# Sums of squares on TensorE: seven tiles added on GpSimd before one float32 product, against fp32r products of each tile's high and low part

### What does this kernel compute?

```python
def rmsnorm_2(x, g):
    xf = x.astype(jnp.float32)
    y = xf * lax.rsqrt(jnp.mean(xf * xf, axis=-1, keepdims=True) + EPS)
    return (y * g.astype(jnp.float32)).astype(x.dtype)
...
    for i in range(DEPTH_2):
        h = rmsnorm_2(x, norm_mix[i])
        ...
        x = x + jnp.concatenate([o_mix, o_mem], axis=-1) @ w_out[i]
        x = x + conv_ffn(rmsnorm_2(x, norm_ffn[i]), ffn_w_up[i], ffn_conv_w[i], ffn_conv_b[i],
                         ffn_w_down[i])
```

### What does the change do?

For the three norms the tile in which GpSimd added seven squares goes. Instead each of the squares 0 to 6 is split as it comes: ScalarE copies it into an fp32r tile (the high part), GpSimd subtracts that from the square (the low part), and TensorE multiplies both parts by an fp32r copy of the ones, adding into the PSUM bank of the sums. These pairs of products stand behind the output or down projection's tiles (pair m - 1 behind tile m; in the output projection pair 0 stands in the middle of tile 2). The square of tile 7 is multiplied in float32 by the ones as before, behind the second step of the norm's first product. One pair of part tiles serves each norm, and the bank of the sums is taken earlier.

```diff
--- before.py
+++ after.py
@@ -503,6 +503,7 @@
 
 def dve_init(e, q, K):
     q.wait_ge(*K.at("ones"))
+    e.tensor_copy(K.onesr[:], K.ones[:]).then_inc(*K.dve.up("onesr"))
     q.wait_ge(*K.at("blk"))
     e.tensor_copy(K.blkr[:], K.blk[:]).then_inc(*K.dve.up("blkr"))
     yield
@@ -1829,10 +1830,12 @@
 
 
 
-def act_square(e, q, K, s, k):
+def act_square(e, q, K, s, k, parts=None):
     t = K.tmp.take(q, ("sq", s, k))
     q.wait_ge(*K.at(("x", s, k)))
     e.activation(t[:], K.xT[:, k, :], ACT.Square).then_inc(*K.act.up(("sq", s, k)))
+    if parts is not None and k < 7:
+        act_part(e, q, K, parts, ("sq", s, k))
 
 
 def act_part(e, q, K, parts, name):
@@ -1855,34 +1858,11 @@
     e.matmul(o, w[:], lo[:], start=False, stop=stop).then_inc(*K.pe.up(made, frees=[(name, "parts")]))
 
 
-def pool_sum(e, q, K, s, k):
-
-
-    t = K.sum7[s]
-    if k == 0:
-        return
-    q.wait_ge(*K.at(("sq", s, k - 1)))
+def pe_sum_whole(e, q, K, s, k):
+    q.wait_ge(*K.at("ones"))
     q.wait_ge(*K.at(("sq", s, k)))
-    if k == 1:
-        for event in K.sum7_after[s]:
-            q.wait_ge(*K.at(event))
-    else:
-        q.wait_ge(*K.at(("sq sum", s, k - 1)))
-    e.tensor_tensor(t[:], K.tmp["sq", s, 0][:] if k == 1 else t[:], K.tmp["sq", s, k][:], ADD).then_inc(
-        *K.pool.up(("sq sum", s, k), frees=[("sq", s, n) for n in ((0, 1) if k == 1 else (k,))]))
-
-
-def pe_sum_seven(e, q, K, s):
-    K.STAT.take(q, ("stat", s))
-    q.wait_ge(*K.at("ones"))
-    q.wait_ge(*K.at(("sq sum", s, 6)))
-    e.matmul(K.bank(("stat", s))[:], K.ones[:], K.sum7[s][:], start=True, stop=False).then_inc(*K.pe.up(("sum", s, 6)))
-
-
-def pe_sum_last(e, q, K, s):
-    q.wait_ge(*K.at(("sq", s, 7)))
-    e.matmul(K.bank(("stat", s))[:], K.ones[:], K.tmp["sq", s, 7][:], start=False, stop=True).then_inc(
-        *K.pe.up(("sum", s, 7), frees=[("sq", s, 7)]))
+    e.matmul(K.bank(("stat", s))[:], K.ones[:], K.tmp["sq", s, k][:], start=k == 0, stop=k == 7).then_inc(
+        *K.pe.up(("sum", s, k), frees=[("sq", s, k)]))
 
 
 PAIRS = {1: [("up0", 0), ("up0", 22)], 2: [("mm", 0), ("mm", 1)], 3: [("up1", 0), ("up1", 22)]}
@@ -1919,8 +1899,7 @@
             q.wait_ge(*K.at((x.gen, "lo", k)))
             z = mm3(e, o[:], hi[:, k, :], lo[:, k, :], x.hi[:, k, :], x.lo[:, k, :], k == 0, k == 7)
             if n == 0 and k == 1:
-                pe_sum_seven(e, q, K, s)
-                pe_sum_last(e, q, K, s)
+                pe_sum_whole(e, q, K, s, 7)
         z.then_inc(*K.pe.up(key, K.used(i)))
         yield
 
@@ -2249,6 +2228,7 @@
 
 def pe_out(e, q, K, l):
     x = Parts(f"o{l}", K.hhi, K.hlo)
+    s = 1 + 2 * l
     early = [k for k in range(8) if k != LATE]
 
     def begin(m):
@@ -2263,6 +2243,11 @@
         if last:
             z.then_inc(*K.pe.up((f"wo{l}", m), K.used(i)))
 
+    def sums(m):
+        if m == 0:
+            K.STAT.take(q, ("stat", s))
+        pe_sum_parts(e, q, K, K.sqo[l], ("sq", s, m), K.bank(("stat", s))[:], K.onesr, m == 0, False, ("sum", s, m))
+
     K.RA.go_on_at(0)
     t0 = begin(0)
     products(t0, early, first=True)
@@ -2274,7 +2259,11 @@
     yield
     for m in range(2, 8):
         t = begin(m)
-        products(t, range(8), first=True, last=True)
+        products(t, range(4), first=True)
+        if m == 2:
+            sums(0)
+        products(t, range(4, 8), last=True)
+        sums(m - 1)
         yield
 
 
@@ -2286,7 +2275,7 @@
 def act_out(e, q, K, l):
     for ms in out_steps():
         for m in ms:
-            act_square(e, q, K, 1 + 2 * l, m)
+            act_square(e, q, K, 1 + 2 * l, m, K.sqo[l])
             act_scaled(e, q, K, 1 + 2 * l, m)
         yield
 
@@ -2308,7 +2297,7 @@
     for ms in out_steps():
         for m in ms:
             if m < 7:
-                pool_sum(e, q, K, 1 + 2 * l, m)
+                pool_part(e, q, K, K.sqo[l], ("sq", 1 + 2 * l, m))
         yield
 
 
@@ -2329,6 +2318,8 @@
                 pe_fm(e, q, K, (up, 22 + ch), x, 8, T)
             yield
         yield
+        if hv == 1 and l == 0:
+            K.STAT.take(q, ("stat", 2))
         for m in range(8):
             i, hi, lo = K.chunk(q, down, hv, m)
             b = K.RA.take(q, (down, hv, m))
@@ -2337,6 +2328,8 @@
                 q.wait_ge(*K.at(("alo", l, hv, k)))
                 z = mm3(e, b[:], hi[:, k, :], lo[:, k, :], ahi[:, k, :], alo[:, k, :], k == 0, k == 10)
             z.then_inc(*K.pe.up((down, hv, m), K.used(i)))
+            if hv == 1 and l == 0 and m:
+                pe_sum_parts(e, q, K, K.sqf, ("sq", 2, m - 1), K.bank(("stat", 2))[:], K.onesr, m == 1, False, ("sum", 2, m - 1))
             if hv == 1 and l == 1 and m:
                 pe_put(e, q, K, m - 1)
             yield
@@ -2398,7 +2391,7 @@
         yield
         for m in range(8):
             if hv == 1 and l == 0:
-                act_square(e, q, K, 2, m)
+                act_square(e, q, K, 2, m, K.sqf)
                 act_scaled(e, q, K, 2, m)
             if hv == 1 and l == 1 and m:
                 put(m - 1)
@@ -2488,7 +2481,7 @@
         yield
         for m in range(8):
             if hv == 1 and l == 0 and m < 7:
-                pool_sum(e, q, K, 2, m)
+                pool_part(e, q, K, K.sqf, ("sq", 2, m))
             yield
 
 
@@ -3084,7 +3077,7 @@
     K.ident, K.identb, K.maskb = sb("ident", [P, P]), sb("identb", [P, P], BF16), sb("maskb", [P, P], BF16)
     K.zerob = sb("zerob", [P, P], BF16)
     K.ones, K.blk = sb("ones", [P, P]), sb("blk", [P, P])
-    K.blkr = sb("blkr", [P, P], F32R)
+    K.onesr, K.blkr = sb("onesr", [P, P], F32R), sb("blkr", [P, P], F32R)
     K.epsc, K.vc, K.small = sb("epsc", [P, 1]), sb("vc", [P, NVEC]), sb("small", [P, 256])
     K.sqs = K.small[:, 96:128].rearrange("p (c v g) -> p c v g", c=4, v=2)
     K.fb, K.sinT, K.cosT = sb("fb", [12, 1]), sb("sinT", [P, 4, 16]), sb("cosT", [P, 4, 16])
@@ -3172,8 +3165,7 @@
                                      Ring(K, ring("fox_pta", 3, [P, 256], s3, [("fs", 13)]).buffers, pt.place),
                                      lambda p: 0 if p < 2 else 1)
     with above(0) as s:
-        K.sum7 = {1 + 2 * l: sb(f"sum7{l}", [P, T], scope=s) for l in range(2)}
-        K.sum7_after = {1 + 2 * l: [(n, "pv", 63), (n, "fin", 7)] for l, n in enumerate(("fox", "mla"))}
+        K.sqo = [pairs(f"sq2{l}", 1, [P, T], s, [(n, "pv", 63), (n, "fin", 7)]) for l, n in enumerate(("fox", "mla"))]
     with above(58880) as s:
         K.xu = tuple(sb(f"x{p}", [P, 8, T], F32R, s) for p in "hl")
     with above(58880) as s:
@@ -3186,7 +3178,7 @@
             if l == 0:
                 K.posi, K.posf, K.ivf = sb("posi", [P, 4], I32, s), sb("posf", [P, 4], scope=s), sb("ivf", [P, 16], scope=s)
                 K.ang, K.kk, K.rr = sb("ang", [P, 4, 16], scope=s), sb("kk", [P, 4, 16], scope=s), sb("rr", [P, 2, 4, 16], scope=s)
-                K.sum7[2], K.sum7_after[2] = sb("sum7f", [P, T], scope=s), []
+                K.sqf = pairs("sqf", 1, [P, T], s)
             else:
                 K.ob = [Buffer(K, sb(f"ob{i}", [P, 4, P], scope=s)) for i in range(2)]
                 K.ob_ring = Ring(K, K.ob)
```

### What does the profiler show before the change?

How to read it: one execution, slowest core, us unless ns; L and a number is a source line. 1 busy time by engine, 2 the same in 40 slices (tenths; PEclk the granted TensorE clock), 3 DMA queues, 4 the chain that set the end, 5 groups by cost and what they waited for, 6 DMA issues and landing times. The chain is left out here.

```text
span 1567.2 us, 22136 instructions
## 1 busy us (share of the span) xinstructions
PE 1532.4 (98%) x9018; PEld 1288.9 (82%) x9018; DVE 824.6 (53%) x1405; ACT 723.4 (46%) x1402; POOL 317.8 (20%) x270
## 2 busy tenths in 40 slices
PE   7999998999999999999999999999999999999999
PEld 6888887998898887888888888668887888888887
DVE  5346556556435755745234443668956544244442
ACT  4346545455654544544124443567844443134431
POOL 0000142001430001344013431032001433024420
PEclk9999999999999999999999999999999999999999
DMA  6212112323220103233223332110022333223331
GB/s 234 75 41 88 54 55 89 129 68 108 78 89 27 39 1 108 82 107 119 90 79 102 100 111 75 48 44 14 16 66 81 105 97 122 80 81 98 114 111 41
DMA packets 37462, 128.07 MB, mean 82 GB/s; under 512 B 4192, under 2 KB 8944, under 8 KB 37360
## 3 DMA queue, kind: packets, MB, share of 16 engines
q1 hardware_dynamic: 37360, 126.65, 24.9%
HBM read 124.54 MB, written 2.10 MB: 81 GB/s over the span
## 5 line engine op out<-in xcount | busy, mean ns | idle before, releaser
L321 PE MATMUL bank<-hhi,whi 128*128 128x512 f32 (+2 forms) x1064 | 418.3, 393 | 2.8 <-ACT hhi L1936 1.8
L323 PE MATMUL bank<-hhi,wlo 128*128 128x512 f32 (+2 forms) x1064 | 414.4, 390 | 0.0
L322 PE MATMUL bank<-hlo,whi 128*128 128x512 f32 (+2 forms) x1064 | 414.2, 389 | 0.0
L312 DVE TENSOR_TENSOR wlo<-wstage,whi 128x1024 fp32r<-128x1024 f32 (+9 forms) x250 | 278.6, 1117 | 112.2 <-ACT whi L302 111.8
L302 ACT CAST whi<-wstage 128x1024 fp32r<-128x1024 f32 (+9 forms) x250 | 236.1, 949 | 135.6 <-PE bank L323 131.7
L2421 DVE SCALAR_TENSOR_TENSOR cr<-bank,vc,cr 128x511 f32<-128x511 f32 (+1 forms) x168 | 125.9, 749 | 217.1 <-ACT cr L2360 214.1
L321 PEld LDWEIGHTS bank<-hhi,whi 128*128 128x128 f32 (+2 forms) x1064 | 198.7, 187 | 49.3 <-ACT hhi L1936 4.3
L323 PEld LDWEIGHTS bank<-hhi,wlo 128*128 128x128 f32 (+2 forms) x1064 | 198.6, 187 | 43.2
L322 PEld LDWEIGHTS bank<-hlo,whi 128*128 128x128 f32 (+2 forms) x1064 | 198.7, 187 | 41.7 <-issue 0.5
L2360 ACT ACTIVATE cr<-bank,vc 128x512 f32<-128x512 f32 x84 | 65.5, 780 | 248.5 <-PE bank L323 246.1
L2466 POOL TENSOR_TENSOR cr<-cr,cr 128x512 f32<-128x512 f32 x44 | 94.4, 2146 | 315.4 <-DVE cr L2421 280.7
(11 more groups left out here) (412 smaller groups left out, 2298.5 us busy)
## 6 DMA issues: line engine op xcount, KB each, us to landing
wstage<-in_wts SPq DMA_DIRECT2D x147, 512.0 KB, 3.5
wstage<-in_wts SPq DMA_DIRECT2D x32, 704.0 KB, 4.0
wstage<-in_wts SPq DMA_DIRECT2D x14, 768.0 KB, 4.3
xT<-in_x SPq DMA_DIRECT2D x4, 512.0 KB, 5.3
xt<-in_x SPq DMA_DIRECT2D x4, 512.0 KB, 5.9
out<-ob SPq DMA_DIRECT2D x8, 256.0 KB, 2.3
U<-in_rel_ext SPq DMA_DIRECT2D x6, 256.0 KB, 9.0
wstage<-in_wts SPq DMA_DIRECT2D x2, 603.0 KB, 3.9
```

Source lines behind the costliest of these rows:

```text
L312: e.tensor_tensor(K.wlo[i % 3][:, p], K.stage[i % 3][:, p], K.whi[i % 3][:, p].bitcast(F32), SUB).then_inc(*K.dve.up(("wlo", i) if last el ...
L321: e.matmul(o, lh, rh, start=start, stop=False)
L322: e.matmul(o, lh, rl, start=False, stop=False)
L323: return e.matmul(o, ll, rh, start=False, stop=stop)
```

### How fast was the old version?

| what | value |
|---|---|
| median of 3 runs | 1568.96 us (1568.64 to 1572.22) |
| profiled execution, its own time | 1568.96 us |
| its span in the profile | 1567.2 us |
| PE (TensorE matmul) busy | 1532.4 us, 98% |
| PEld (weight load, overlaps PE) busy | 1288.9 us, 82% |
| DVE (VectorE) busy | 824.6 us, 53% |
| ACT (ScalarE) busy | 723.4 us, 46% |
| POOL (GpSimd) busy | 317.8 us, 20% |
| share of the chain that ended last, by engine | PE 21%, DVE 1%, ACT 1%, POOL 0% |

### What was expected?

TensorE was taken to bound the kernel in the sums and norms; 7.0 us for added products, less 0.9 hidden in gaps, plus 0.6 of waiting, gave 6.7 us more: 1575.7 us, range 1573.0 to 1578.5.

### What happened to the run time?

New time over old: 1.006, so slower.

The changed kernel takes 1579.49 us, median of 6 runs (1578.4 to 1585.92), against 1570.28 us (1568.64 to 1572.38, 6 runs) before: 9.2 us more, a ratio of 1.006 with a 95% interval of 1.0045 to 1.0077. Eight further runs of it on record took 1577.45 to 1584.76 us; the median of all fourteen is 1579.67 us.

A forecast was written before the change was run, and what follows sets the result against it.

The forecast's parts named there:

- TensorE bounds this part: In the three norms: TensorE is full, so added fp32r products less the dropped float32 ones cost 7.0 us together.
- The last pair hides in the gap ahead of the norm: Behind two output projections: the last fp32r pair (0.46 us) falls into TensorE's 0.83 us wait, twice, giving back 0.9 us.
- The splitting itself should keep up: During the tiles' matmuls: a copy and a 1.30 us GpSimd subtraction fit inside a tile of over 5 us.
- The term for the end of the norms: At the divided tiles: TensorE, done 0.86 us earlier, may wait for the logarithm behind a weight split; 0.6 us added.
- The strongest rival: All three stretches' idle time, 3.9 us, is filled by added products, leaving 3.1 us: 1572.1 us, within 0.3%; chance 0.13.

### Why the prediction had the direction but too small a size

The main cause of the slowdown is TensorE's own time for the added products. The change gives the busiest engine 42 fp32r products of 0.23 us, 9.6 us, takes three float32 products of 0.86 us from it, and takes nothing from GpSimd, whose 18 additions give way to 21 subtractions of the same length and for which TensorE waited in no norm. With the added products alone left out, and all of ScalarE's and GpSimd's new work still there, the kernel took 1570.52 us against 1572.22 us before (ratio estimated at 0.9994, 0.9981 to 1.0007); this also takes away the wait for the part tiles that is told below.

**TensorE bounds this part, so work moved there costs its full time: right.** In the three norms the fp32r pairs added 0.45 to 0.47 us each, in step with the pace of 0.23 us of the large products, and the three dropped float32 products gave 2.57 us back for a forecast of 2.6. The Trainium skill ("FP8 and Floating Point Precision", section "TensorE Precision Notes") says that a true float32 product makes four passes through the array. The trace agrees roughly: 0.86 us against 0.227 us for an fp32r product is 3.8 times. This is why one float32 product over a sum of seven tiles is cheap beside seven pairs of fp32r ones.

**The last pair hides in the gap ahead of the norm, 0.9 us in two projections: right.** TensorE's wait for VectorE's last addition fell from 0.83 to 0.38 us in both.

**"The splitting itself should keep up": wrong, by 1.3 us.** The prediction set the work of splitting one square against the time of one output tile, and both engines have that time. It overlooked that all squares of a norm share one pair of part tiles (a high and a low one), and that the first pair is multiplied only in the middle of output tile 2, while tiles 0 and 1 come close together. In the first of the two projections ScalarE waited 1.82 us for it, with two chunks of weights behind it in its order; these came 2.45 us late, and TensorE waited for them. With a second pair of part tiles and nothing else changed, each output projection became 0.66 us shorter and TensorE's wait for the weights was as before the change.

**The term for the end of the norms, 0.6 us: right in kind for two of three norms, too small.** The prediction said that a weight split stands ahead of the logarithm (ScalarE's first step from the sums to the norm's factor), so that TensorE, done 0.86 us earlier, may wait about that long, and then put in 0.6 us for all three norms together. TensorE lost time in each: 0.92, 0.38 and 0.50 us, 1.80 us in all. With that split cut to an eighth in both kernels, the lag that the changed kernel builds up behind the float32 product fell from 1.8 to 0.5 us. In the two norms behind the output projections it fell from 1.42 to 0.13 us: there the logarithm of the kernel before started no earlier, since it waits for its second float32 sum. So about 1.3 us of the 1.8 come from the split ahead of the logarithm. VectorE's half of the split was cut with ScalarE's; in the changed kernel it ends within 0.1 us of the factor (at 629.3 and 629.2 us in the first norm), so these runs don't tell the two halves apart.

In the middle norm the 0.38 us stayed, because there the split holds the logarithm in both kernels (cutting it gained 0.74 us in each). The starts in the traces account for it: the logarithm comes 3.14 us behind tile 7's square before and 3.13 us after, but TensorE's last pair of fp32r products moved its first product of the norm from 0.98 to 0.53 us ahead of that square. Of the 0.86 us that TensorE saves, 0.45 us are met by this, and some 0.4 us are waited for. No run tested this part by itself.

With the two terms as measured the sum is 7.0 - 0.9 + 1.3 + 1.8 = 9.2 us, as measured (9.2 us between the medians, 9.29 us in the three norms of the trace); the forecast of 6.7 us lacked 1.3 us of the first and 1.2 us of the second. The time forecast, 1575.7 us, missed by 3.8 us: 2.5 us for these two terms, and 1.3 us because it was counted from 1568.96 us, the median of three runs of the kernel before, where six runs gave 1570.28 us.

**The strongest rival, that the idle time swallows 3.9 us of the added products: wrong.** The added products filled 0.9 of the 1.7 us that TensorE waits ahead of two norms, and nothing else. Most of the rest, 1.8 us, lies at the end of the norms, where TensorE waits for ScalarE's high parts, and that part grew to 3.0 us.

### What carries over to other kernels?

Work moved from an idle engine to the one that is busy 98% of the time costs what its instructions last there; summing on a slack engine first and multiplying once is worth keeping, even where the one product is 3.8 times as dear. When an engine in front of the bottleneck gets a new step, follow its order: what waits for a single buffer also holds back everything issued behind it, here the weights. And time saved on the bottleneck ahead of a chain that something else starts is lost again at that chain's end: ask what releases the chain before the saving is put in the sum.

### What was not expected of the hardware?

TensorE's granted clock can fall to about half (its lower level, 1.2 of 2.4 GHz) while the engine is full, and in one execution and not in the other. Busy time, granted clock, DMA share and GB/s of TensorE in three stretches of the same work, in the changed kernel:

```profile
140.00:165.00 25.00, 24.39 (x132) 1.00 0.10 35
165.00:172.00 7.00, 7.00 (x31) 1.00 0.45 150
172.00:179.00 7.00, 7.00 (x20) 0.51 0.14 30
```

The same stretches in the kernel before:

```profile
140.00:165.00 25.00, 24.39 (x132) 1.00 0.09 33
165.00:172.00 7.00, 7.00 (x31) 1.00 0.47 150
172.00:179.00 7.00, 7.00 (x33) 1.00 0.24 75
```

TensorE did the same up to 172 us, with no idle time in the 7 us ahead, and then got 20 instead of 33 matmuls through in 7 us. The work there lies 400 us ahead of the change. The profile of the kernel before is the exception: in the seven others the clock over these last 7 us was 0.51 to 0.76, also in the two that are variants of the kernel before. By the end of that stretch and a second fall near 280 us, which both have (0.86 from 272 to 284 us), the changed kernel's trace lagged by 3.35 us; in the six other profiles of this study, whatever their kernel, the lags ahead of the first norm came to between 1.7 and 5.3 us, with no order by what was changed. A difference of a few us between two single profiles of this kernel is therefore no evidence until it is read by stretch.
